# SBUF tiles placed at multiples of 512 bytes, warm-up matmuls in fp32r, and the rotary embedding moved from GpSimd to VectorE

### Which function is being tuned?

```python
def _rope(x):
    ...
    x1, x2 = jnp.split(x.astype(jnp.float32), 2, axis=-1)
    return jnp.concatenate([x1 * cos - x2 * sin, x2 * cos + x1 * sin], -1).astype(x.dtype)
def _swiglu(x, w_gate, w_up, w_down):
    return (jax.nn.silu(x @ w_gate) * (x @ w_up)) @ w_down
def reference(x, ...):
        h = _layer_norm(DEEPNORM_ALPHA * h + 0.5 * _swiglu(h, ffn1_w_gate[l], ffn1_w_up[l], ffn1_w_down[l]), ...)
        mix = _mixer(h, w_in[l], ...)   # rope on q and k; NSA and dilated attention
        h = _layer_norm(DEEPNORM_ALPHA * h + mix, ...)
        h = _layer_norm(DEEPNORM_ALPHA * h + 0.5 * _swiglu(h, ffn2_w_gate[l], ...), ...)
```

### Which lines change?

The small tiles are allocated first, then a pad to the next multiple of 512 bytes; since the large tiles have sizes that are multiples of 512, all of them down to the attention tiles then begin at such a multiple. The six float32 warm-up matmuls at the two layer norms become 10 fp32r matmuls of 512 columns and 20 of 256. The rotation leaves GpSimd: VectorE does it in three steps at three successive slots, in most chunks straight from PSUM in place of the copy that it did before; the two chunks of the first queries are copied as before and then rotated.

```diff
--- before.py
+++ after.py
@@ -43,7 +43,8 @@
 
 OUT_PIECES = ((0, 1024), (0, 512), (512, 1280), (1280, D))
 
-WARM_START, WARM_H, WARM_LN = 2, 4, 6
+WARM_START, WARM_H = 2, 4
+WARM_LN = ((COLS, 10), (TOKENS, 20))
 ALPHA = 2.0 ** 0.25
 EPS = 1e-5
 
@@ -232,6 +233,17 @@
             return ctx.enter_context(nc.semaphore(name))
 
 
+        small = sb("small", [P, TILES * N_CMP + TILES + P])
+        vec_rows = sb("vec_rows", [64, P])
+        pos_rows = sb("pos_rows", [CMP_BLOCK, 2, P])
+        vecT = sb("vecT", [P, 4 * KT + 2 * CMP_BLOCK])
+        stats = sb("stats", [P, TILES, OUT_CHUNKS, 6])
+        ln_s = sb("ln_s", [P, 8, TILES])
+        mv = sb("mv", [P, TILES, 2])
+
+        at = 1152 + 4 * (160 + 128 + 256 + 128 + 48 + 16 + 8)
+        if at % 512:
+            sb("pad", [P, (512 - at % 512) // 4])
         raw = sb("raw", [P, RING, SLOT])
         w_hi = sb("w_hi", [P, RING, SLOT], F32R)
         w_lo = sb("w_lo", [P, RING, SLOT], F32R)
@@ -249,13 +261,6 @@
         coef = sb("coef", [P, 2, 8], F32, over)
         over.close()
         affine = sb("affine", [P, 2, 2, TOKENS])
-        small = sb("small", [P, TILES * N_CMP + TILES + P])
-        vec_rows = sb("vec_rows", [64, P])
-        pos_rows = sb("pos_rows", [CMP_BLOCK, 2, P])
-        vecT = sb("vecT", [P, 4 * KT + 2 * CMP_BLOCK])
-        stats = sb("stats", [P, TILES, OUT_CHUNKS, 6])
-        ln_s = sb("ln_s", [P, 8, TILES])
-        mv = sb("mv", [P, TILES, 2])
 
         over = ExitStack()
         hT_hi = sb("hT_hi", [P, FT, TOKENS], F32R, over)
@@ -1090,6 +1095,59 @@
                 if p_ == 2:
                     nc.vector.tensor_tensor(o_b, o_b, o_dil[2], ALU.add).then_inc(ob_ready, 1)
 
+            def heads_of(v):
+                return v.rearrange("p t (h n) -> p t h n", n=HEAD)
+
+            def rope_sines(src, heads):
+
+                at = heads_of(rot_tmp[:, :, 0:heads * HEAD])
+                sin_a = rope[:, 1, :, 0:64].unsqueeze(2).broadcast_to([P, TILES, heads, 64])
+                sin_b = rope[:, 1, :, 64:128].unsqueeze(2).broadcast_to([P, TILES, heads, 64])
+                v = heads_of(src)
+                nc.vector.tensor_tensor(at[:, :, :, 0:64], v[:, :, :, 64:128], sin_a, ALU.mult)
+                link(nc.vector.tensor_tensor(at[:, :, :, 64:128], v[:, :, :, 0:64], sin_b, ALU.mult))
+
+            def rope_cosines(src, dst, heads):
+                cos = rope[:, 0].unsqueeze(2).broadcast_to([P, TILES, heads, HEAD])
+                return nc.vector.tensor_tensor(heads_of(dst), heads_of(src), cos, ALU.mult)
+
+            def rope_sum(dst, heads):
+                nc.vector.tensor_tensor(dst, dst, rot_tmp[:, :, 0:heads * HEAD], ALU.add).then_inc(roped, 1)
+
+            def take_chunk(order, step):
+
+                kind, c, dst = MIX_ORDER[order][0], mix_acc + order, chunk_buf(order)
+                src, emptied = acc_pair(c), acc_emptied[c % 2]
+                if step == 0:
+                    wait_acc_full(dve, mix_slot + 8 * (order + 1))
+                if order == 0 or kind == "v":
+                    if step == 0:
+                        nc.vector.tensor_copy(dst, src).then_inc(emptied, 1)
+                    return
+                if order == 1 and step == 0:
+                    dve.wait_ge(mix_consts_loaded, 48)
+                if order in (3, 4):
+                    turned = (rot_q, rot_k)[order - 3][:, :, :]
+                    if step == 0:
+                        nc.vector.tensor_copy(dst, src).then_inc(emptied, 1)
+                    elif step == 1:
+                        dve.wait_ge(emptied, c // 2 + 1)
+                        rope_sines(dst, HPG)
+                    else:
+                        link(rope_cosines(dst, turned, HPG))
+                        rope_sum(turned, HPG)
+                    return
+                heads = 2 if kind == "kv" else HPG
+                w = heads * HEAD
+                if step == 0:
+                    rope_sines(src[:, :, 0:w], heads)
+                elif step == 1:
+                    if kind == "kv":
+                        link(nc.vector.tensor_copy(dst[:, :, w:], src[:, :, w:]))
+                    rope_cosines(src[:, :, 0:w], dst[:, :, 0:w], heads).then_inc(emptied, 1)
+                    dve.wait_ge(emptied, c // 2 + 1)
+                    rope_sum(dst[:, :, 0:w], heads)
+
             last_pv = pl.at[("pv", len(UNITS) - 1, 1)] + LAG
             for pos in range(MIX_SLOTS):
                 if pos >= 3:
@@ -1116,9 +1174,8 @@
                 if end == 7 and order >= 0:
                     kind, col = MIX_ORDER[order]
                     c = mix_acc + order
-                    if kind != "gate":
+                    if kind == "cmp":
                         wait_acc_full(dve, mix_slot + 8 * (order + 1))
-                    if kind == "cmp":
 
                         gx, gt = gelu_x[:, 0], gelu_x[:, 1]
                         if col:
@@ -1128,8 +1185,10 @@
                         link(nc.vector.tensor_tensor(gt, gx, gx, ALU.mult))
                         link(nc.vector.tensor_scalar(gt, gt, 0.044715, 1.0, ALU.mult, ALU.add))
                         nc.vector.tensor_tensor(gt, gt, gx, ALU.mult).then_inc(gelu_in, 1)
-                    elif kind != "gate":
-                        nc.vector.tensor_copy(chunk_buf(order), acc_pair(c)).then_inc(acc_emptied[c % 2], 1)
+                for step in range(3):
+                    order, end = divmod(pos - LAG - step, 8)
+                    if end == 7 and order >= 0 and MIX_ORDER[order][0] in ("kv", "q", "k", "v"):
+                        take_chunk(order, step)
                 if pos >= LAG + 2:
                     order, end = divmod(pos - LAG - 2, 8)
                     if end == 7 and MIX_ORDER[order][0] == "cmp":
@@ -1277,12 +1336,19 @@
                 for _ in range(n):
                     nc.tensor.matmul(bank[:, b, :], a, v, start=True, stop=True)
 
+            def warm_rounded():
+
+                for cols, n in WARM_LN:
+                    for _ in range(n):
+                        nc.tensor.matmul(bank[:, 3, 0:cols], act_lo[:, 0, 0:P],
+                                         act_hi.rearrange("p k n -> p (k n)")[:, 0:cols], start=True, stop=True)
+
             def first_chunk(f, n0, c0):
 
                 wait_acc_free(pe, c0, 0, 2, 0)
                 if f:
                     wait_bank_free(pe, T[("x", f, 3)])
-                    keep_warm(WARM_LN, 3)
+                    warm_rounded()
                 else:
                     pe.wait_ge(zeros_ready, 1)
                     keep_warm(WARM_START, 3, hid[:, 0, 0:P], hid[:, 0, :])
@@ -1427,16 +1493,21 @@
                     buffered(3 + g)
                     src = chunk_buf(3 + g)
                 else:
-                    pe.wait_ge(roped, 2 + g if kind == SLC else 4 + 2 * g)
-                    src = rot_q
+                    pe.wait_ge(roped, 3 + g if kind == SLC else 5 + 2 * g)
+                    src = (rot_q, rot_k)[g] if kind == SLC else chunk_buf(7 + 3 * g)
                 heads_T([src[:, tile, h * HEAD:(h + 1) * HEAD] for h in range(HPG)], t)
 
             def keys(name, t):
 
                 _, u, tile = name
                 kind, g, _ = UNITS[u]
-                pe.wait_ge(roped, 1 if kind == SLC else 5 + 2 * g)
-                heads_T([rot_k[:, tile, h * HEAD:(h + 1) * HEAD] for h in range(HPG)], t)
+                if kind == SLC:
+                    pe.wait_ge(roped, 2)
+                    src = [chunk_buf(1 + h // 2)[:, tile, h % 2 * HEAD:(h % 2 + 1) * HEAD] for h in range(HPG)]
+                else:
+                    pe.wait_ge(roped, 6 + 2 * g)
+                    src = [chunk_buf(8 + 3 * g)[:, tile, h * HEAD:(h + 1) * HEAD] for h in range(HPG)]
+                heads_T(src, t)
 
             def scores(name, t):
                 _, u, j = name
@@ -1641,40 +1712,6 @@
                 ins.then_inc(pool_step, 1)
                 pool.wait_ge(pool_step, steps[0])
 
-            def rotate(src, dst, tmp, heads):
-
-                cos = rope[:, 0].unsqueeze(2).broadcast_to([P, TILES, heads, HEAD])
-                sin_a = rope[:, 1, :, 0:64].unsqueeze(2).broadcast_to([P, TILES, heads, 64])
-                sin_b = rope[:, 1, :, 64:128].unsqueeze(2).broadcast_to([P, TILES, heads, 64])
-                s_, d_, t_ = (v.rearrange("p t (h n) -> p t h n", n=HEAD) for v in (src, dst, tmp))
-                link(nc.gpsimd.tensor_tensor(t_[:, :, :, 0:64], s_[:, :, :, 64:128], sin_a, ALU.mult))
-                link(nc.gpsimd.tensor_tensor(t_[:, :, :, 64:128], s_[:, :, :, 0:64], sin_b, ALU.mult))
-                link(nc.gpsimd.tensor_tensor(d_, s_, cos, ALU.mult))
-                return d_, t_
-
-            def projected(order):
-                c = mix_acc + order
-                pool.wait_ge(acc_emptied[c % 2], c // 2 + 1)
-
-            jobs = [0]
-
-            def rotate_job(parts, dst, readers):
-
-                for r in readers:
-                    wait_filled(pool, T[r])
```

(24 more changed lines are left out.)

### What did one profiled run look like?

The page is one execution under the profiler, slowest core; times in us unless marked ns, Lnnn a source line. Parts: engine busy times, 40 slices in busy tenths (PEclk is TensorE's granted clock), DMA queues, the critical chain, the costliest instruction groups (busy, mean ns, idle before and its releaser), DMA issues.

```text
span 2298.0 us, 27758 instructions
## 1 busy us (share of the span) xinstructions
PE 2258.4 (98%) x10293; PEld 1848.0 (80%) x10293; DVE 1246.2 (54%) x1169; ACT 955.7 (42%) x1095; POOL 105.0 (5%) x56
## 2 busy tenths in 40 slices
PE   9999999999999998999999999999999999999997
PEld 7888888878888787888888888877888888878885
DVE  4555545444444567675675466556554545544445
ACT  4344444433333544444344443454444443433333
POOL 0000000000000023030150000000000000000001
PEclk9999999999999999999999999999999999999999
DMA  7655555655555566555455556555555565566553
GB/s 259 200 183 192 180 186 190 197 170 184 192 186 188 147 184 197 173 163 166 141 165 155 174 178 214 187 165 180 193 178 189 189 198 189 183 210 187 188 187 124
DMA packets 221174, 419.72 MB, mean 183 GB/s; under 512 B 14896, under 2 KB 23856, under 8 KB 220336
## 3 DMA queue, kind: packets, MB, share of 16 engines
q1 hardware_dynamic: 221104, 418.78, 57.6%
HBM read 416.63 MB, written 2.10 MB: 182 GB/s over the span
## 4 chain that ended last, share of the span: by engine, by line
PE 96%; DVE 2%; ACT 1%; issue 1%; DMA 0%; ACTq 0%; SPq 0%; DVEq 0%
PE acc L425 30%; PE acc L427 30%; PE acc L426 30%; PE bank L460 1%; PE bank L1519 1%; DVE w_lo L411 1%; PE bank L1472 1%; PE bank L1372 0%; PE bank L1493 0%; PE acc L1569 0%; PE acc L1571 0%; PE acc L1570 0%; PE bank L1476 0%; DMA raw<-in_ffn_w_gate_dram 0%; ACT affine L679 0%
## 5 line engine op out<-in xcount | busy, mean ns | idle before, releaser
L411 DVE TENSOR_TENSOR w_lo<-raw,w_hi 128x1024 fp32r<-128x1024 f32 x776 | 964.9, 1261 | 612.9 <-ACT w_hi L406 605.6
L406 ACT ACTIVATE w_hi<-raw 128x1024 fp32r<-128x1024 f32 x776 | 810.2, 1058 | 880.3 <-PE acc L427 831.1
L425 PE MATMUL acc<-w_hi,act_hi 128*128 128x512 f32 x2240 | 891.4, 398 | 7.8 <-DVE act_lo L874 5.2
L427 PE MATMUL acc<-w_hi,act_lo 128*128 128x512 f32 x2240 | 875.8, 391 | 0.0
L426 PE MATMUL acc<-w_lo,act_hi 128*128 128x512 f32 x2240 | 873.7, 390 | 0.0
L425 PEld LDWEIGHTS acc<-w_hi,act_hi 128*128 128x128 f32 x2240 | 421.6, 188 | 96.0 <-DVE act_lo L874 8.2
L427 PEld LDWEIGHTS acc<-w_hi,act_lo 128*128 128x128 f32 x2240 | 421.1, 188 | 91.0
L426 PEld LDWEIGHTS acc<-w_lo,act_hi 128*128 128x128 f32 x2240 | 422.0, 188 | 84.1
L425 PE MATMUL acc<-w_hi,hT_hi 128*128 128x512 f32 x704 | 281.1, 399 | 0.9 <-DVE hT_lo L863 0.9
L427 PE MATMUL acc<-w_hi,hT_lo 128*128 128x512 f32 x704 | 277.4, 394 | 0.0
L426 PE MATMUL acc<-w_lo,hT_hi 128*128 128x512 f32 x704 | 276.0, 392 | 0.0
(11 more groups left out here) (187 smaller groups left out, 940.2 us busy)
## 6 DMA issues: line engine op xcount, KB each, us to landing
raw<-in_ffn_w_gate_dram SPq DMA_DIRECT2D x176, 512.0 KB, 4.4
raw<-in_ffn_w_up_dram SPq DMA_DIRECT2D x176, 512.0 KB, 4.4
raw<-in_ffn_w_down_dram SPq DMA_DIRECT2D x176, 512.0 KB, 3.8
raw<-in_w_in_dram SPq DMA_DIRECT2D x176, 512.0 KB, 3.8
raw<-in_w_o_dram SPq DMA_DIRECT2D x32, 512.0 KB, 5.0
raw<-in_w_branch_a_dram SPq DMA_DIRECT2D x16, 512.0 KB, 5.0
raw<-in_cmp_k_w_dram SPq DMA_DIRECT2D x8, 512.0 KB, 4.4
raw<-in_cmp_v_w_dram SPq DMA_DIRECT2D x8, 512.0 KB, 4.8
```

Of the source, the lines that this page charges most:

```text
L406: nc.scalar.activation(w_hi[:, r, :], raw[:, r, :], ACT.Copy).then_inc(hi_done, 1)
L411: nc.vector.tensor_tensor(w_lo[:, r, :], raw[:, r, :], w_hi[:, r, :].bitcast(F32), ALU.subtract).then_inc(lo_done, 1)
L425: nc.tensor.matmul(o, ah, hi, start=first and k == 0, stop=False)
L427: mm = nc.tensor.matmul(o, al, hi, start=False, stop=last and k == SLOT_KT - 1)
```

### What were the times without the change?

| | before |
|---|---|
| median of 3 runs | 2300.44 us (2297.95 to 2300.96) |
| the profiled execution: its own time, and its span | 2299.77 us, 2298.0 us |
| TensorE (PE) busy, share of the span | 2258.4 us, 98% |
| PE weight loads (PEld) | 1848.0 us, 80% |
| VectorE (DVE) | 1246.2 us, 54% |
| ScalarE (ACT) | 955.7 us, 42% |
| GpSimd (POOL) | 105.0 us, 5% |
| mean granted TensorE clock | 0.994 of full speed |
| chain that ended last | PE 96%, DVE 2%, ACT 1%, issue 1% |

### What was expected?

TensorE was taken to bound the kernel: 2300.4 us less 16 us for matmul pace and 2 us for the rotation, nothing for the warm-ups, about 2282 us; 8 times in 10 between 2220 and 2291 us.

### Did it help?

Run time went down by 0.88%.

The changed kernel takes 2280.31 us (2279.26 to 2280.99 in 4 runs) against 2300.7 us: a ratio of 0.9912, 95% interval 0.99 to 0.9924, so about 20 us or 0.9% faster. The time is within 2 us of the forecast.

The account below looks back on a forecast made before the run.

Parts of the forecast that it names:

- TensorE's pace bounds the kernel: Whole kernel: TensorE busy for 98% of the span and 96% of the chain that ended last, so matmul distance and few waits count.
- the size of the gain: Down projections and products with `oT`: 2112 and 288 matmuls, 2400 in all, times 6.7 ns, gives 16 us.
- the other 6720 matmuls: Matmuls moving from 128 past to a multiple of 512: nothing taken in the likeliest case, as no row shows its worth.
- the reason for the pace: Gate/up against down stage: the 6 to 7 ns a matmul put down to where the stationary tile begins.
- The case that was priced as an upside: All 9120 large matmuls: another 6.7 ns each from the move to multiples of 512, 61 us more, 2223 us.
- 2 us for the rotation: Compression slots: TensorE's 7.3 us wait for `w_lo` shrinks without GpSimd, against about 4 us of rotation there; net gain 2 us.
- nothing from the warm-ups: Layer norms: new warm-ups take some 4.6 us in place of 5.3 us, inside the same wait, so gain nothing.

### Why was the prediction right, and where its reason was wrong?

**The main cause.** The kernel became faster because the stationary tiles of the down and branch projections (`hT`, `oT`) now begin at the same place modulo 512 bytes as the weight tiles that move through TensorE. Before, they began 32 bytes past a multiple and the weights 128 past; a 128x512 fp32r matmul then took 232.8 ns from start to start, and 226.2 ns after the change (200 us of the down stage divided by its 859 and 884 matmuls). 2400 matmuls times 6.6 ns are 15.8 us, and the stages in which they lie became 15.6 us shorter. With a pad of 96 bytes ahead of `hT` in the old kernel, which brings `hT`, `oT` and the attention tiles to the weights' place and moves nothing ahead of them, the kernel took 2282.73 us, against 2280.31 us for the whole change and about 2300.5 us before.

**Right: that TensorE's pace bounds the kernel, and the size of the gain.** The forecast compared the distance between matmul starts in two stages that share one weight ring, 227 against 233 ns, and put the difference on 2400 matmuls: 16 us. The runs gave 15.6 us. It took nothing for the other 6720 matmuls, whose two operands were already at one place; their steady pace stayed at 226 to 227 ns.

**Wrong: the reason for the pace.** The prediction said that the difference comes from where the stationary tile begins. It is the distance between the two operands. With the stationary tiles 32 bytes past a multiple of 512 and the weights at multiples, the kernel took 2331.85 us; with the weights at 32 and the stationary tiles at multiples, 2331.86 us; with both at 32, 2280.88 us. The number came out all the same by the luck of this layout: to put every large tile at a multiple of 512 also puts `hT` and `oT` at the weights' place, so the two rules agree on these 2400 matmuls. The case that was priced as an upside, another 6.7 ns on all matmuls from their move to multiples of 512 (2223 us), could not come by the rule of the distance, as the distance of those operands was zero before and after.

**Not to be told from noise: 2 us for the rotation.** With the rotation gone from GpSimd, VectorE did what was forecast: the rotation added 26.5 us to it, where the forecast had 26, the 30x256 product of the compression slots fell from 2.15 us to 0.41 us, and the subtraction that makes `w_lo` from 1261 to 1224 ns in the mean over the kernel. What it gained outweighs the rotation: VectorE is busy for 1236.9 us, before for 1246.2 us. With the layout alone changed and the rotation left on GpSimd, the product still took 2.15 us. The Trainium skill, SBUF — State Buffer, section "Who interferes with whom", says that a VectorE instruction with two SBUF inputs contends with a GpSimd instruction that reads SBUF; the trace agrees with that (2.15 against 0.41 us). Little of it reached TensorE: its wait for `w_lo` in the compression slots fell from 7.3 to 5.5 us. The length of the mixer does not decide it: it is 565.6 us in the changed kernel and 564.9 us with the layout alone and the rotation on GpSimd, but in these two profiles TensorE's clock was at its lower level (1.2 GHz) for 10.2 us and for 6.8 us of it. The changed kernel without its pad, with 6.8 us too, has a mixer of 563.7 us. In all, layout alone is at 2281.0 us and the whole change at 2280.3 us: no difference that can be measured.

**Right: nothing from the warm-ups.** They take 4.82 us in place of 5.31 us and end inside the same wait for the layer norm.

**Outside the 2400 matmuls: 3 us.** The span also lost 1.5 us up to the end of the first gate/up stage and 1.4 us in the mixer. The first looks like chance: 0.7 us is an earlier first large matmul (10.15 us, before 10.88 us), and the rest goes with the clock at the start. In the first 20 us the mean granted clock was 0.83 before and 0.91 after, with the lower level for 6.8 and 3.4 us; the changed kernel without its pad, at 0.83 again, ended the stage at 504.73 us, as the kernel before (504.84 us). The mixer's 1.4 us is about what the wait for `w_lo` lost (1.8 us), but no run separates it; it is below the scatter of the kernel before (2297.95 to 2302.33 us).

**What stays open.** Why the distance matters was not shown. The Trainium skill, SBUF — State Buffer, section "Who interferes with whom", also says that TensorE has two independent read ports, one for the moving operand and one for the weight load, and that it never waits on anyone. These runs do not look at ports and do not contradict that for other engines. They do show that TensorE's own two operands are not without effect on each other, and the measurement decides: a mere shift of one operand against the other by 32 bytes costs 6.6 ns a matmul. In the traces the load of the next stationary tile overlaps the running matmul, so a meeting of the two reads is a natural guess, but no run takes the load away, and none tried distances other than 0, 32, 128 and the three below a multiple (32, 64 and 96 short). That the rule goes by 512 and not by 256 is thus not shown either, as no run has a distance of 256. What the traces do rule out is a meeting with the writes into the weight ring, which moved as a whole in every run: in the down stage of the kernel before, the 68 steps beside which neither VectorE nor ScalarE worked average 232.0 ns, and the 79 during which none of the core's DMA packets was under way 232.7 ns, as slow as the others.

### What carries over to other kernels?

Where one engine's pace bounds the kernel, compare the distance between starts of the same instruction in different stages before anything else: at the same granted clock, a difference of 3% there points at something in the program, and here it could be had for a pad of 96 bytes. Place the stationary and the moving operand of large fp32r matmuls at the same address modulo 512, the one distance that was fast here; that one of them, or both, lie at a round address earned nothing by itself. And when two stages differ, test the explanation by moving each operand alone and then both together: the run with both moved was the first that told "start" from "distance".

### What did the runs show of the hardware that was not expected?

The pace of a 128x512 fp32r matmul by the distance of the stationary tile's start from the moving tile's, modulo 512 bytes, at the full granted clock, from 200 us of the down stages divided by the number of matmuls (each some 0.5 ns low, as matmuls that reach into the window count): 0 bytes 226.2 ns (four kernels, at starts 0, 32 and 128 past a multiple), 32 bytes 232.8 ns, 128 bytes 231.7 ns; 64 bytes short of a multiple 228.6 ns, 96 short 232.8 ns, 32 short 232.8 ns. It does not simply grow with the distance.

The good pace is one of unbroken streams. In the mixer, where small attention matmuls break in between the slots, the changed kernel's large matmuls start some 230 ns apart behind a break, at distance zero:

```profile
975.05 0.40 PE L430 MATMUL acc<-w_hi,act_hi 128*128 128x512 f32 x1
...
976.89 0.39 PE L432 MATMUL acc<-w_hi,act_lo 128*128 128x512 f32 x1
977.12 0.60 PE L1438 MATMUL bank<-small,rot_k 128*128 128x128 f32 x4
```

Eight steps from 975.05 to 976.89 us are 230 ns each. Over the whole mixer (steps of 250 ns and more left out) the first ten steps behind a break average 230.0 ns and the later ones 226.8 ns; with the stationary tiles off by 32 bytes they average 232.6 and 233.5 ns. So a wrong distance costs less behind a break, 2.6 ns in place of 6.6. With some 860 steps of each kind in the mixer that is about 8 us, where 6.6 ns on all of them would be 11 us.

The mixer became longer by less than that. The marks at the ends of the first gate/up stage, of the first down stage (where the mixer begins) and of the mixer, with the stationary tiles off by 32 bytes:

```profile
516.78 1.22 DVE hid L861
769.84 1.23 DVE resid L904
1339.24 1.23 DVE ln_nat L1093
```

The first gate/up stage ended 13.5 us later than in the changed kernel (503.31 us), while the mixer became only 3.8 us longer (569.4 against 565.6 us). The rest goes with TensorE's clock. The windows view from 760 to 920 us, first of the changed kernel and then of the one with the stationary tiles off, has the granted clock third from the end:

```profile
760.00:920.00 160.00, 153.76 (x792) 130.58 (x791) 106.39 (x113) 75.31 (x89) 7.49 (x8) 0.97 0.61 182
```

```profile
760.00:920.00 160.00, 153.53 (x770) 126.48 (x769) 103.17 (x113) 75.39 (x89) 7.56 (x8) 1.00 0.59 172
```

The changed kernel's mixer was at the lower level (1.2 GHz) for 10.2 us, in three stretches at waits of TensorE of 1.9 to 2.9 us; in the other kernel the clock did not fall at waits of the same length, for a reason that no run shows. Half the speed for 10.2 us is worth about 5 us, by estimate, and 8 less 5 is near the 3.8 us. The mixer is thus where most of the missing time lies: the kernels with one operand off by 32 bytes lost 51 us and not the 61 us that 6.7 ns on all 9120 matmuls would give.
